# A new order of transposes, copies and sums in the mixer of a two-layer decoder with mixture of experts

**Trace summary.** One profiled execution on the slowest core, in us unless ns is written; L12 is line 12 of the kernel. 1 busy time (PEld: TensorE's weight loads), 2 busy tenths in 40 slices (PEclk: granted clock), 3 DMA queues, 4 the chain that ended last, 5 costly groups with the idle time before them and its releaser, 6 DMA issues.

```text
span 1179.1 us, 16292 instructions
## 1 busy us (share of the span) xinstructions
PE 1057.6 (90%) x6040; PEld 585.0 (50%) x6040; DVE 434.6 (37%) x1061; ACT 201.8 (17%) x479; POOL 33.5 (3%) x46
## 2 busy tenths in 40 slices
PE   8999988998998888888999999899998899888885
PEld 5665654444554444444456656445554444444442
DVE  3875542222322222222368657222322222222224
ACT  1245121111111111111122532111111111111110
POOL 0010010000000000000000102000000000000001
PEclk9999999999999998999999999999999999999898
DMA  9867689999999999999994776999999999999996
GB/s 336 292 234 285 267 338 420 420 420 420 421 420 420 420 420 421 420 421 419 395 321 178 285 286 250 387 419 421 420 422 419 422 421 420 420 420 421 419 421 235
DMA packets 85026, 442.68 MB, mean 375 GB/s; under 512 B 11008, under 2 KB 26496, under 8 KB 36864
## 3 DMA queue, kind: packets, MB, share of 16 engines
q1 hardware_dynamic: 84704, 441.60, 92.6%
q0 software_dynamic: 144, 0.58, 0.1%
q10 hardware_dynamic: 144, 0.07, 0.0%
HBM read 441.16 MB, written 1.05 MB: 375 GB/s over the span
## 4 chain that ended last, share of the span: by engine, by line
PE 45%; SPq 40%; DMA 5%; DVE 4%; issue 3%; ACT 1%; DVEq 0%; POOL 0%
SPq L365 26%; SPq L369 13%; PE bank L630 9%; PE bank L960 7%; PE bank L979 6%; PE bank L756 5%; DMA w_odd<-in_moe_w 5%; PE bank L1011 4%; PE bank L1016 3%; PE bank L620 2%; PE bank L986 1%; PE bank L726 1%; PE bank L741 1%; ACT moe L1528 1%; DMA w_even<-in_w_in 1%
## 5 line engine op out<-in xcount | busy, mean ns | idle before, releaser
L960 PE MATMUL bank<-moe,x 128*128 128x128 f32 x960 | 233.1, 402 | 0.0
L960 PEld LDWEIGHTS bank<-moe,x 128*128 128x128 f32 x960 | 230.7, 334 | 0.0
L1528 ACT ACTIVATE moe<-bank 128x512 f32<-128x512 f32 (+2 forms) x190 | 101.6, 544 | 730.0 <-PE bank L979 359.8
L1016 PE MATMUL bank<-moe 128*128 128x512 f32 x256 | 118.4, 605 | 24.1 <-DVE moe L1482 24.1
L1456 DVE COPY moe<-bank 128x512 f32<-128x512 f32 x64 | 44.3, 692 | 245.3 <-PE bank L979 245.0
L979 PE MATMUL bank<-w_odd,moe 128*32 128x512 f32 x1024 | 119.2, 611 | 15.3 <-DMA w_odd<-in_moe_w 15.3
L979 PE MATMUL bank<-w_even,moe 128*32 128x512 f32 x1024 | 118.3, 609 | 13.4 <-DMA w_even<-in_moe_w 10.4
L1016 PEld LDWEIGHTS bank<-moe 128*128 128x128 f32 x256 | 46.0, 189 | 99.0 <-DVE moe L1482 51.4
L630 PE MATMUL bank<-w_even,w_odd 128*128 128x384 f32 x240 | 81.3, 489 | 0.0
L979 PEld LDWEIGHTS bank<-w_odd,moe 128*32 128x32 f32 x1024 | 31.0, 111 | 97.5 <-issue 76.7
L979 PEld LDWEIGHTS bank<-w_even,moe 128*32 128x32 f32 x1024 | 31.1, 111 | 96.0 <-issue 69.4
(11 more groups left out here) (179 smaller groups left out, 840.0 us busy)
## 6 DMA issues: line engine op xcount, KB each, us to landing
w_even<-in_moe_w SPq DMA_DIRECT2D x192, 1024.0 KB, 26.1
w_odd<-in_moe_w SPq DMA_DIRECT2D x184, 1024.0 KB, 26.4
w_even<-in_w_in SPq DMA_DIRECT2D x24, 768.0 KB, 11.8
w_odd<-in_w_out SPq DMA_DIRECT2D x4, 2048.0 KB, 13.8
w_odd<-in_moe_w SPq DMA_DIRECT2D x16, 512.0 KB, 16.8
w_even<-in_w_in SPq DMA_DIRECT2D x4, 832.0 KB, 11.0
x<-in_x SPq DMA_DIRECT2D x2, 512.0 KB, 6.7
w_odd<-in_ln_g SPq DMA_DIRECT2D x2, 512.0 KB, 3.8
```

What stands on the lines that cost most here:

```text
L960: last = mm(bank[2 + c // 4][:, c % 4 * P:(c % 4 + 1) * P], xc[:, t, c, :], chosen[:, t, :], start=t == 0, stop=t == 1)
L1016: return mm(Y[t][h][:, :], scatter[:, t * P:(t + 1) * P], y_rows[:, h * 512:(h + 1) * 512], start=False, stop=True, skip_group_check=True)
L1528: return fn(dst, src, ACT.Copy)
```

**Old kernel.**

| | before |
|---|---|
| median of 3 runs (lowest, highest) | 1181.0 us (1180.78, 1181.09) |
| the profiled execution, its span | 1181.09 us, 1179.1 us |
| TensorE, VectorE, ScalarE, GpSimd busy | 90%, 37%, 17%, 3% of the span |
| moved by DMA | 442.68 MB, mean 375 GB/s |
| layer 0: first quarter product, first expert matmul (from the chain) | 22.18 us, 158.54 us |
| layer 1: the same two | 603.66 us, 739.67 us |

**Reference program.**

```python
D_MODEL, SEQ, DEPTH = 1024, 256, 2
N_EXPERTS, TOP_K, D_EXPERT = 64, 2, 256

def hybrid_mixer(x, w_in, q_norm, w_uq, kv_norm, w_ukv, w_out):
    h = x @ w_in
    c_q, c_kv, k_r, qkv_b, qkv_c = jnp.split(h, offs, axis=-1)
    ...
    o_a = mla_attention(c_q, c_kv, k_r, q_norm, w_uq, kv_norm, w_ukv)
    o_b = moba_attention(apply_rope(qb, cos, sin), apply_rope(kb, cos, sin), vb)
    o_c = dilated_attention(apply_rope(qc, cos, sin), apply_rope(kc, cos, sin), vc)
    o = jnp.concatenate([o_a, o_b, o_c], axis=1).transpose(0, 2, 1, 3).reshape(B, S, MIX_W)
    return o @ w_out

def one_block(args):  # of moe_ffn: the rows of one expert
    toks, e = args
    xb = x_pad[toks]
    hb = jax.nn.silu(xb @ w1[e]) * (xb @ w3[e])
    return hb @ w2[e]

def reference(x, ...):
    for l in range(DEPTH):
        mix = hybrid_mixer(x, w_in[l], ...)
        x = layer_norm(ALPHA * x + mix, ln1_g[l], ln1_b[l])
        ffn = moe_ffn(x, router_w, router_b, moe_w1[l], moe_w3[l], moe_w2[l])
        x = layer_norm(ALPHA * x + ffn, ln2_g[l], ln2_b[l])
    return x
```

**Change tried.**

- The scales of the second layer norm lie in the third of the odd buffers of w1 and w3, where the mixer keeps values and later queries, instead of the fourth even buffer of w2. VectorE and ScalarE wait for the finished rows (`x_ready`) before they write there. The load of the first batch's fourth w2 (1 MB) moves from behind the last attention pair to right behind the mixer's weight blocks.
- In layer 1 VectorE finishes the rows of the layer before (scale and shift, two tiles) between the first combinations instead of behind the attention, and the loads of the router wait for that. GpSimd prepares the router without waiting for the eighth combination.
- Two weight sums move behind later combinations on VectorE, and the first combination moves behind the normalised latents.
- TensorE takes the value product of pair 3 right behind its transposes, then the last quarter product and the last rotary turn; scores of pairs 5 and 6 and the transposes of pair 4 change places, and four chunks of the output projection stand together behind the value product of pair 4. ScalarE's order follows: exponentials 10 and 11 come ahead of the copies of pair 4.

```diff
--- before.py
+++ after.py
@@ -163,7 +163,7 @@
         qT, kT = (q0, q1), (k0, k1)
         va = part(NT * MLA_HEADS * VDIM).rearrange("p (t h d) -> p t h d", t=NT, h=MLA_HEADS)
         s3 = s_part()
-        ln2_gb = w2_even[:, 3 * W2:3 * W2 + 2 * DM].rearrange("p (v d) -> p v d", v=2)
+        ln2_gb = w13_mem[:, 2 * W13:2 * W13 + 2 * DM].rearrange("p (v d) -> p v d", v=2)
 
         within(w2_mem)
         xT = part(DC * SEQ).rearrange("p (c t) -> p c t", c=DC)
@@ -388,8 +388,8 @@
                              allow_slow_non_contiguous=True).then_inc(mla_w_in.sem, 16)
                 for b in range(3, 7):
                     load_block(b)
-
-                after(sp, l, prod, 1)
+                load_w2(0, 3, 0)
+                after(sp, l, x_ready, 4)
                 sp.dma_start(router.rearrange("p (h c) e -> p h (c e)", h=2),
                              a["router_w"].rearrange("(h p c) e -> p h (c e)", h=2, c=4)).then_inc(router_in.sem, 16)
                 sp.dma_start(router_bias, a["router_b"].partition_broadcast(P)).then_inc(router_in.sem, 16)
@@ -425,9 +425,6 @@
 
                 after(sp, l, o_psum, PAIRS)
                 load_w13(1, 2, 1)
-
-                after(sp, l, x_ready, 4)
-                load_w2(0, 3, 0)
 
                 after(sp, l, mix_psum, 3)
                 load_w13(1, 1, 1)
@@ -506,8 +503,6 @@
 
                 after(pool, l, router_in, 32)
                 after(pool, l, cols_in, 96)
-
-                after(pool, l, comb, 8)
                 pt = nc.gpsimd.tensor_tensor
                 steps = [0]
 
@@ -841,26 +836,25 @@
                 value_pair(2)
                 product_4(2)
                 turn_pair(3)
+                value_pair(3)
                 product_3(2)
                 turn(7)
-                value_pair(3)
-
-
-                turn_pair(4)
                 after(pe, l, ropT_sb, 8)
                 score_pair(5)
+
 
                 pe.wait_ge(consts_in.sem, 16)
                 after(pe, l, sums_ok, 1)
                 for v in range(2):
                     last = mm(bank[7][:, v * NE:(v + 1) * NE], const("ones"), fold_mem[v][:, 0, :], start=True, stop=True)
                 last.then_inc(sums_psum.sem, 1)
-                out_chunk(0, 0, 0)
-                out_chunk(0, 0, 1)
+
+
+                turn_pair(4)
+                score_pair(6)
                 value_pair(4)
-                score_pair(6)
-                out_chunk(0, 0, 2)
-                out_chunk(0, 0, 3)
+                for c in range(4):
+                    out_chunk(0, 0, c)
                 turn_pair(5)
                 score_pair(7)
                 value_pair(5)
@@ -1188,13 +1182,13 @@
                 squares(1)
                 ts(ms[:, 0:2], sumsq[:, 0:2], 1.0 / Q_LORA, RMS_EPS, ALU.mult, ALU.add)
                 ts(ms[:, 2:4], sumsq[:, 2:4], 1.0 / KV_LORA, RMS_EPS, ALU.mult, ALU.add).then_inc(pow_in.sem, 1)
-                combine(1, 0, 2, 1, rope_home(0), spare(0, 0), r_bank[0])
                 weight_sum(0, 3)
                 after(v, l, pow_out, 1)
                 for t in range(NT):
                     for i, (o, n) in enumerate(((0, Q_LORA), (Q_LORA, KV_LORA))):
                         last = ts(c0[:, t, o:o + n], c0[:, t, o:o + n], rstd[:, 2 * i + t:2 * i + t + 1], None, ALU.mult)
                 last.then_inc(c_norm.sem, 1)
+                combine(1, 0, 2, 1, rope_home(0), spare(0, 0), r_bank[0])
                 weight_sum(0, 4)
                 v.wait_ge(consts_in.sem, 16)
                 turn_rope(0, 0)
@@ -1204,8 +1198,12 @@
                               halves(rot[:, 0:ROPE], 1, ROPE // 2), *tables(ROPE, t, 1)))
                     nc.vector.tensor_copy(turned(kan, t),
                                           kr[:, t, :].unsqueeze(1).broadcast_to([P, MLA_HEADS, ROPE]))
+                if l:
+                    finish_rows(0)
                 combine(2, 0, 4, 3, rope_home(1), spare(0, 2), r_bank[0])
                 turn_rope(1, 1)
+                if l:
+                    finish_rows(1)
                 combine(3, 0, 6, 3, rope_home(2), spare(0, 2), t_bank[0])
                 turn_rope(2, 1)
                 combine(4, 0, 7, 2, rope_home(3), spare(0, 1), r_bank[0])
@@ -1240,14 +1238,16 @@
                 weight_sum(1, 1)
                 weight_sum(1, 2)
                 weight_sum(1, 3)
+
+                after(v, l, x_ready, 4)
                 combine(1, 1, 2, 1, vg[0][:, 0, :], spare(1, 0), r_bank[1])
                 weight_sum(1, 4)
                 weight_sum(2, 1)
-                weight_sum(2, 2)
-                weight_sum(2, 3)
                 combine(2, 1, 4, 3, rope_home(4), spare(1, 2), r_bank[1])
                 turn_rope(4, 1)
+                weight_sum(2, 2)
                 combine(3, 1, 6, 3, vg[0][:, 1, :], spare(1, 2), t_bank[1])
+                weight_sum(2, 3)
                 combine(4, 1, 7, 2, rope_home(5), spare(1, 1), r_bank[1])
                 mask(0)
                 mask(1)
@@ -1289,8 +1289,6 @@
                     scale_probs(n)
                     scale_probs(n + 1)
 
-                if l:
-                    finish_rows(0)
 
                 after(v, l, sums_psum, 1)
                 stt(out=router, in0=bank[7][:, 0:NE].unsqueeze(1).broadcast_to([P, DC, NE]), scalar=-1.0 / DM, in1=router,
@@ -1300,7 +1298,6 @@
                 def add_mix(t, h):
                     cols = slice(h * 512, (h + 1) * 512)
                     after(v, l, mix_psum, 2 * t + h + 1)
-                    after(v, l, x_ready, 2 * t + 2)
                     signal(stt(out=x[:, t, cols], in0=x[:, t, cols], scalar=float(ALPHA), in1=mix_bank[t][h][:, :],
                                op0=ALU.mult, op1=ALU.add), z_ready, 2 * t + h + 1)
                     return nc.vector.bn_stats(stats[:, t, h, :], x[:, t, cols])
@@ -1406,8 +1403,6 @@
                 moments(0, 4, LN_EPS)
                 link(nc.vector.memset(find_one, BIG))
                 link(nc.vector.memset(find_mem, BIG))
-                if l:
-                    finish_rows(1)
                 after(v, l, router_in, 32)
                 scores(0)
                 select(0)
@@ -1632,6 +1627,8 @@
                 exps(2)
                 exps(3)
                 copy_bank(2, 1)
+
+                after(act, l, x_ready, 4)
                 for i in range(3):
                     if i:
                         copy_bank(2, i + 1)
@@ -1641,13 +1638,12 @@
                     take_output(i)
                     exps(5 + 2 * i)
                 take_turned(3)
+                take_output(3)
                 take_roped(7, kT[1], 1)
-                take_output(3)
+                exps(10)
+                exps(11)
                 for i in range(4, 8):
                     take_turned(i)
-                    if i == 4:
-                        exps(10)
-                        exps(11)
                     take_output(i)
                     if i < 6:
                         exps(2 * i + 4)
```

**Estimate beforehand.** The prediction took the end to be set by how early each layer's first expert batch starts, with TensorE full in the mixer. Waits of 3.1 us per layer plus 0.5 us in layer 1 summed to 6.7 us: 1187.0 us (1182.5 to 1191.0).

**After the run.** Slower: a run takes 1.2% more time than it did.

The changed kernel takes 1195.31 us (median of 4 runs, 1194.87 to 1195.78) against 1180.89 us for the kernel before: 14.4 us more by these medians. All runs of the changed kernel lie between 1192.66 and 1196.02 us, and the ratio is 1.0115 (95% interval 1.0101 to 1.013), which is 13.6 us. The profiled execution took 1196.02 us, its span is 1194.1 us, 15.0 us more than before. TensorE is busy 1062.6 us (1057.6 before) and GpSimd 43.5 us (33.5 before), for the same number of instructions.

The account below looks back on a forecast made before the run.

Parts of the forecast that it names:

- the case held against it: Expert stream: short by the 1 MB load, moving it returns up to 2.4 us a layer, giving 1176.5 us; chance of faster 0.10.
- The new order of attention pairs 3 to 5: TensorE in the mixer: same work, so the new order only adds waits, 0.7, 0.7 and about 1.2 us in each layer.
- The three waits: TensorE, each layer: value product of pair 3 0.7 us, scores of pair 5 0.7 us, value product of pair 4 about 1.2 us.
- The latent scores: Mixer, each layer: a weight sum and its rotary step on VectorE now precede the third combination, so they wait about 0.5 us.
- The finished rows of layer 1: VectorE, layer 1: 5.6 us early mostly fills gaps, costing about 0.5 us; taking them out of the routing chain gains nothing.
- The early expert load: DMA queues in the mixer: moving the 1 MB load earlier only fills idle DMA time, booked at nothing.
- Each microsecond in the mixer passes on to the end: Mixer to end: all 6.7 us pass on, since the experts' weight stream begins with the first batch.

**Why the prediction had the direction right and the size wrong.**

The forecast was 1187.0 us (1182.5 to 1191.0), and the kernel takes 1195.3 us, 14.4 us more than before. The terms of the forecast add up to 6.7 us, which from 1181.0 us gives 1187.7 and not 1187.0; the case held against it, 2.4 us saved in each layer, gives 1176.2 and not 1176.5. Neither slip explains the miss.

**The main cause of the outcome, which the forecast left out.** The change takes away GpSimd's wait ahead of its router preparation. That work of about 6 us then runs beside VectorE's last rotary steps, in layer 1 beside its weight sums too. In layer 0 four of these steps take 0.52, 0.65, 0.84 and 0.50 us instead of 0.22, 0.22, 0.29 and 0.29 us. The second weight sum behind them ends 4 us later in layer 0 (1.6 us of it from an earlier wait, below), and TensorE waits 2.4 us for it in layer 0 and 2.2 us in layer 1, of which 0.6 us is not GpSimd's (finished rows, below). In both layers the granted clock then falls to 0.50 (1.2 GHz). The product that meets it takes 4.16 and 4.51 us instead of 2.82; with the transposes behind it that is 1.7 us in each layer. By the trace this cause makes 7.4 of the 15.0 us by which the profiled execution is longer, and the new order of the attention pairs, which was forecast, 4.8 us. With that one wait put back the changed kernel lost 7.8 us instead of 14.4. With it alone taken out of the kernel before, 3.8 us were lost, in layer 0. In layer 1 that kernel lost nothing, as GpSimd began 14.4 us behind the first quarter product; in the changed kernel it begins 25.7 us behind it, since the router's loads now wait for the finished rows, and meets VectorE where TensorE needs its result. The forecast priced DMA, TensorE, ScalarE and VectorE, and did not follow the line removed on GpSimd, an engine busy 3% of the span. The step that failed is its sum, which lacked this term.

The Trainium skill, in "SBUF — State Buffer", section "Who interferes with whom", says that a VectorE instruction with two inputs in SBUF contends with a GpSimd instruction that reads SBUF, that the shared port pair is an exclusive lock, and that the order of issue decides who blocks. The trace agrees where VectorE comes first, at GpSimd's power step ahead of the latents (the reciprocal square roots that normalise them). GpSimd, with the columns of the timeline:

```profile
27.24 2.41 POOL L498 TENSOR_TENSOR small<-small,constants 128x4 f32<-128x4 f32 x1 [15.00 <-DVE small L1184]
```

VectorE beside it:

```profile
26.99 1.75 DVE L1154 TENSOR_TENSOR w_even<-w_even 128x1536 f32<-128x1536 f32 x1
29.75 1.00 DVE L1189 TENSOR_SCALAR w_odd<-w_odd,small 128x256 f32<-128x256 f32 x4 [1.01 <-POOL small L498]
```

The weight sum starts first and ends at 28.74 us; the power step, 1.04 us long in the kernel before, ends 0.9 us after that. In the kernel before the power step comes first, and the same weight sum starts inside it:

```profile
27.42 1.04 POOL L501 TENSOR_TENSOR small<-small,constants 128x4 f32<-128x4 f32 x1 [15.02 <-DVE small L1190]
```

```profile
27.97 1.76 DVE L1160 TENSOR_TENSOR w_even<-w_even 128x1536 f32<-128x1536 f32 x1
```

There the sum is not held until 28.46 us, the power step's end, but keeps its 1.76 us, so these rows show the block in one direction only. In the stretch of the router preparation both engines' steps are longer; that the port is the reason there too is argued and not shown by a run of its own. That GpSimd's work is the cause is shown by putting its wait back and by taking it out alone.

**The move of the first combination had no term.** The first combination is the VectorE addition that completes the first block of the input projection; it now stands behind the normalised latents. In layer 0 the product behind it waits 1.5 us, of which the longer power step makes 1.0 (VectorE idle ahead of its next step). In layer 1 no such wait shows, and the VectorE time that this move frees shortens the wait for the finished rows from 1.9 to 0.6 us, so the move nets about nothing: with GpSimd's wait and the pair order put back the kernel took 1.0028 of before, and with the combination put back as well 1.0025.

**The new order of attention pairs 3 to 5 on TensorE and ScalarE can only add waits.** Right, in kind and nearly in size. The three waits were put at 0.7, 0.7 and 1.2 us and measure 0.63, 0.58 and 1.16 us in each layer, 4.8 us in all. The order alone, in the kernel before, costs a ratio of 1.0042 (1.0026 to 1.0059). These waits alone make the kernel slower, so the direction was no luck. Put back as before in the changed kernel, the order gave 6.7 us: the waits and, in the execution traced, the 1.7 us of slow clock in layer 1, which did not come.

**The latent scores (the first scores behind the projection's second block pair) wait 0.5 us.** They wait 0.3 us in each layer, behind the copy, the rotary step and the weight sum that the forecast named.

**The finished rows of layer 1 (VectorE applies the last layer norm's scale and shift early) cost 0.5 us early and free nothing late.** They take 5.2 us of VectorE. With GpSimd's router work out of the way, TensorE waits 0.6 us behind them, as VectorE's load there suggests; no run moved them alone. From layer 1's first quarter product to its first experts nothing is gained: with GpSimd's wait and the pair order put back it takes 137.1 us against 136.2 before, more by the two waits that stay (0.6 and 0.3 us).

**The early expert load is worth nothing.** The times agree, though no run moved this load alone: from the first experts to the next layer's first product it takes 445.2 us (445.0 before), and from layer 1's experts to the end 439.0 us (439.4 before). Of the 2.4 us a layer that were held possible nothing shows.

**Each microsecond in the mixer passes on to the end.** Right: 8.5 us in layer 0 and 6.7 us in layer 1 make up the span's 15.0 us within 0.2 us.

The sum of what TensorE lost, from the trace: layer 0, 2.4 (weight sum) + 1.7 (slow clock) + 2.4 (pairs) + 1.5 (first combination) + 0.3 (latent scores) = 8.3 of 8.5 us; layer 1, 2.2 + 1.7 + 2.4 + 0.3 = 6.6 of 6.7 us.

What stays open is why the clock did not fall in layer 1 when the pair order was put back, with a like wait of 2.3 us ahead of the same product.

**What to carry to other kernels.**

Where one engine is full and the others just keep up with it, a wait taken from an idle engine is a change like any other: find where its work now runs, and what VectorE does there, before booking it as free. Here two elementwise streams on VectorE and GpSimd slowed each other, so lay them into different stretches where you can, above all when VectorE's next result is awaited. A later load can move such work as well as a removed wait does. In a chain without idle time each consumer needs other work between itself and its producer's copy; put back to back, it waited 0.6 to 1.2 us here.

**What the runs showed of the hardware that was not expected.**

- A GpSimd step on 128 by 4 elements takes 1.02 us with VectorE idle beside it (layer 1 of the kernel before) and 2.41 us behind a VectorE sum with both inputs in SBUF. GpSimd's router multiplications, 1.18 us for two, take 4.09 us beside the weight sums of layer 1, two of which themselves take 2.05 us instead of 1.76.
- A single wait of 2.2 to 2.5 us cost TensorE 1.7 us more at a granted clock of 0.50, which came after the matmuls had begun again and lasted about 3 us: in both layers of the changed kernel, in layer 0 with the pair order put back, and in layer 0 of the kernel before without GpSimd's wait. A wait of 2.3 us, and one of 1.9 us, passed in layer 1 of other runs with the clock at 1.00.
